# A two-layer decoder trunk with a top-2 mixture of experts on one core: how the overflow of an expert beyond 128 rows is computed and loaded, and how row tiles are routed

## The diff under test

- An overflow round uses split products like the others: ScalarE makes the high part and VectorE the low part of each of its six units, of its rows and of its activations, and TensorE runs three matmuls for each float32 one.
- The first two units of a round (`W_PAIR[0]` and `[1]`) now lie in memory of their own (`WOV`). They are loaded by GpSimd after the scatter of expert 12, in both layers and also where no round follows. The four others go where the experts' rows were (`WX`), loaded after the last expert's up product as before, now by GpSimd instead of ScalarE.
- The rows of round n+2 are gathered after the scatter of round n, and the first two units of round n+1 are loaded and split during round n, also where there is no such round. The read-back waits for them too.
- The choice of experts is made for each tile of rows by comparing all pairs of values (`choose`), and tiles 0 to 2 are done before the last tile's logits. The ranks of tiles 0 and 1 are summed ahead of the last transpose. What only the weights need comes after the first two gathers are released.
- The matmuls of the table of slots come after the first expert's gate product, and VectorE's marks for it after the low part of the first rows.
- The list of overflow rounds has one entry for each partition instead of one for each column.

```diff
         with ExitStack() as r3o:
             WOV = sb("WOV", [P, 2, UNIT], on=r3o)
+        with ExitStack() as r3l:
+            WOL = sb("WOL", [P, 2, UNIT], F32R, on=r3l)
...
-        W_PAIR = [WX[:, j, :] for j in range(4)] + [WOV[:, j, :] for j in range(2)]
+        W_PAIR = [WOV[:, j, :] for j in range(2)] + [WX[:, j, :] for j in range(4)]
+        W_LOW = [WOL[:, j, :] for j in range(2)] + [WXL[:, j, :] for j in range(4)]
...
+        HIGHS = {"w2": 5, "w3": 6, "w4": 7, "w5": 8, "a": 9, "x0": 10, "x1": 11, "w0": 12, "w1": 13}
+        LOWS = {"w2": 5, "w3": 6, "w4": 7, "a": 8, "w5": 9, "x0": 10, "x1": 11, "w0": 12, "w1": 13}
+        FIRST_HIGHS = {"w0": 1, "w1": 2, "x0": 3, "x1": 4}
+        FIRST_LOWS = {"w0": 1, "x0": 2, "x1": 3, "w1": 4}
+        def high_unit(layer, j):
+            return WH[:, (UP[layer] + (0, 1, 2, 3, 2, 3)[j]) % SPLIT, :] if j else WOH[:, :]
...
+                def ranks(t):
+                    pe.wait_ge(S["mask16_ready"], NT * layer + t + 1)
+                    for b in range(t):
+                        pe.matmul(ps[0][:, t * 16:(t + 1) * 16], ones_r, M[:, b, :], start=b == 0, stop=False)
+                    return pe.matmul(ps[0][:, t * 16:(t + 1) * 16], before_r, M[:, t, :], start=t == 0, stop=True)
+                pe.wait_ge(S["counting_ready"], 1)
+                ranks(0)
+                ranks(1)
                 transpose_rows(NT - 1)
                 logits(layer, n_norm, NT - 2)
                 logits(layer, n_norm, NT - 1)
-                pe.wait_ge(S["mask16_ready"], layer + 1)
...
+                ranks(2)
+                ranks(3).then_inc(S["rank_done"], 1)
...
                         gather_transposes(layer, 0, 0)
-                        slot_table(layer)
...
                             if isinstance(i, int):
+                                slot_table(layer)
                                 gather_transposes(layer, 1, 1)
...
+            def overflow_open(v):
+                pe.wait_ge(v["gathered"], 16)
+                extra_transposes(v)
+            def overflow_pe(n, v, layer):
+                pe.wait_ge(v["low"], 9 * n + FIRST_LOWS["x1"])
                 for j in range(4):
-                    pe.wait_ge(v[f"weights{j}"], 16 * n + 16)
+                    if j:
+                        pe.wait_ge(v["low"], 9 * n + (FIRST_LOWS["w1"], LOWS["w2"], LOWS["w3"])[j - 1])
                     for k in range(4):
-                        last = pe.matmul(ps[j // 2][:, :], XO[:, 4 * (j % 2) + k, :],
-                                         W_PAIR[j][:, k * 512:(k + 1) * 512],
-                                         start=j % 2 == 0 and k == 0, stop=j % 2 == 1 and k == 3)
+                        c = slice(k * 512, (k + 1) * 512)
+                        last = mm3(pe, ps[j // 2][:, :], XOH[:, 4 * (j % 2) + k, :], XOL[:, 4 * (j % 2) + k, :],
+                                   high_unit(layer, j)[:, c], W_LOW[j][:, c], j % 2 == 0 and k == 0,
+                                   j % 2 == 1 and k == 3)
                     last.then_inc(v["used"], 1)
+                pe.wait_ge(v["gathered"], 16 * n + 32)
+                extra_transposes(v)
                 pe.wait_ge(v["glu"], n + 1)
                 for k in range(4):
                     last = pe.transpose(ps[6][:, k * P:(k + 1) * P], AG[:, k * P:(k + 1) * P], ident)
                 last.then_inc(v["a_pe"], 1)
-                pe.wait_ge(v["a_copied"], n + 1)
                 for j in range(2):
-                    pe.wait_ge(v[f"weights{4 + j}"], 16 * n + 16)
+                    pe.wait_ge(v["low"], 9 * n + LOWS["a" if j == 0 else "w5"])
                     for k in range(4):
-                        last = pe.matmul(ps[2 + j][:, :], AO[:, k, :], W_PAIR[4 + j][:, k * 512:(k + 1) * 512],
-                                         start=k == 0, stop=k == 3)
+                        c = slice(k * 512, (k + 1) * 512)
+                        last = mm3(pe, ps[2 + j][:, :], ATH[:, k, :], ATL[:, k, :], high_unit(layer, 4 + j)[:, c],
+                                   W_LOW[4 + j][:, c], k == 0, k == 3)
                     last.then_inc(v["used"], 1)
...
+                        extra_high(OV[layer], layer, 0, 16)
+                        act.wait_ge(S["unit_used"], UP[layer] - 2)
+                        extra_high(OV[layer], layer, 1, 16)
                 moe_steps(act, layer, split, step)
-                overflow(act, layer, lambda n, v: overflow_act(n, v, layer))
-            def extra_count(layer):
-                act.wait_ge(S["extra_ready"], layer + 1)
-                return act.value_load(extra_i[0:1, 0, 0:1], min_val=0, max_val=EXTRA)
-            def load_units(n, v, js):
-                which, base = (2, 0) if js[0] < 4 else (3, 4)
-                at = slice(n, n + 1) if isinstance(n, int) else bass.ds(n, 1)
-                first = act.value_load(extra_i[0:1, which, at], min_val=0, max_val=UNITS - 1 - len(js))
-                for j in js:
-                    if not isinstance(n, int):
-                        act.wait_ge(v["used"], 6 * n + j - 5)
-                    act.dma_start(W_PAIR[j], weight_stream[bass.ds(first + (j - base + 1), 1)].rearrange("u p f -> p (u f)"))\
-                        .then_inc(v[f"weights{j}"], 16)
+                overflow(act, layer, lambda v: extra_rows(v, 1), lambda n, v: overflow_act(n, v, layer))
+            def extra_high(v, layer, j, loaded):
+                act.wait_ge(v[f"weights{j}"], loaded)
+                act.activation(high_unit(layer, j), W_PAIR[j], ACT.Copy).then_inc(v["high"], 1)
+            def extra_rows(v, first):
+                for half in range(2):
+                    act.wait_ge(v["x_pe"], first + half)
+                    act.activation(XOH[:, 4 * half:4 * half + 4, :],
+                                   ps[4 + half][:, :].rearrange("p (k s) -> p k s", k=4), ACT.Copy)\
+                        .then_inc(v["high"], 1)
             def overflow_act(n, v, layer):
...
+                extra_high(v, layer, 2, 16 * n + 16)
+                extra_high(v, layer, 3, 16 * n + 16)
                 act.wait_ge(v["used"], 6 * n + 2)
                 act.activation(SG[:, :], ps[0][:, :], ACT.Silu).then_inc(v["silu"], 1)
+                act.wait_ge(v["used"], 6 * n + 3)
+                extra_high(v, layer, 4, 16 * n + 16)
+                act.wait_ge(v["used"], 6 * n + 4)
+                extra_high(v, layer, 5, 16 * n + 16)
                 act.wait_ge(v["a_pe"], n + 1)
...
-                load_next((0, 1, 2, 3))
-                load_next((4, 5))
+                act.activation(ATH[:, :, :], ps[6][:, :].rearrange("p (k s) -> p k s", k=4), ACT.Copy)\
+                    .then_inc(v["high"], 1)
+                extra_rows(v, 2 * n + 3)
+                extra_high(v, layer, 0, 16 * n + 32)
+                extra_high(v, layer, 1, 16 * n + 32)
...
+            def choose(layer, t):
+                sets = [P, 5, 4, 4]
+                values = lg[:, t, :].rearrange("p (s e) -> p s e", s=5)
+                other, own = values.unsqueeze(2).broadcast_to(sets), values.unsqueeze(3).broadcast_to(sets)
+                dve.tensor_tensor(above, other, own, ALU.is_gt)
+                link(dve.tensor_tensor(equal, other, own, ALU.is_equal))
+                link(dve.tensor_tensor(equal, equal, earlier.unsqueeze(1).broadcast_to(sets), ALU.mult))
+                link(dve.tensor_tensor(above, above, equal, ALU.add))
+                link(dve.tensor_reduce(place_in_set[:, t, :, :], above, AX.X, ALU.add))
+                link(dve.tensor_scalar(r4[:, 2, t, :], place_in_set[:, t, 0, :], 0.0, None, ALU.is_equal))
+                dve.scalar_tensor_tensor(out=mask16[:, t, :].rearrange("p (g e) -> p g e", g=4),
+                                         in0=place_in_set[:, t, 1:5, :], scalar=2.0,
+                                         in1=r4[:, 2, t, :].unsqueeze(2).broadcast_to([P, 4, 4]),
+                                         op0=ALU.is_lt, op1=ALU.mult).then_inc(S["mask16_ready"], 1)
             def routed_block(layer, name, u0, m, n):
                 for t in range(NT):
...
                         split.to(MOE[layer])
                     if t == NT - 1:
                         low(n, t)
+                        logits_out(layer, m, t - 1)
+                    tile_rstd(m, t)
+                    rows(m, t)
+                    if 0 < t < NT - 1:
+                        logits_out(layer, m, t - 1)
+                    if t:
+                        choose(layer, t - 1)
+                    if t == 1:
                         split.to(MOE[layer] + 1)
-                    tile_rstd(m, t)
-                    if t < NT - 1:
-                        rows(m, t)
-                    if t:
-                        logits_out(layer, m, t - 1)
                     if t < NT - 1:
                         low(n, t)
                 logits_out(layer, m, NT - 1)
+                choose(layer, NT - 1)
...
-                top(group, 0, 2, 1)
...
```

(111 more changed lines are left out.)

132 lines of the change are left out of this document (49 added, 83 removed).

## The program it belongs to

```python
def hier_moe(h, w_rg, b_rg, w_re, b_re, w_gate, w_up, w_down):
    f32 = jnp.float32
    group_logits = (h @ w_rg + b_rg).astype(f32)
    group_probs = jax.nn.softmax(group_logits, axis=-1)
    g_idx = jnp.argmax(group_logits, axis=-1)
    g_w = jnp.take_along_axis(group_probs, g_idx[..., None], axis=-1)
    expert_logits = (jnp.einsum('bsd,dge->bsge', h, w_re) + b_re).astype(f32)
    in_group = jnp.take_along_axis(expert_logits, g_idx[..., None, None], axis=2)[:, :, 0, :]
    top_vals, top_idx = lax.top_k(in_group, MOE_TOP_K)
    top_w = jax.nn.softmax(top_vals, axis=-1) * g_w
    expert_id = g_idx[..., None] * MOE_EXPERTS_PER_GROUP + top_idx
    combine = jnp.sum(jax.nn.one_hot(expert_id, MOE_N_EXPERTS, dtype=f32) * top_w[..., None],
                      axis=-2).astype(h.dtype)

    def per_row(args):
        hb, cb = args
        a = jnp.einsum('sd,edf->sef', hb, w_gate)
        b = jnp.einsum('sd,edf->sef', hb, w_up)
        act = jax.nn.silu(a) * b * cb[:, :, None]
        return jnp.einsum('sef,efd->sd', act, w_down)

    return lax.map(per_row, (h, combine))

# in each layer
h = h + hier_moe(rms_norm(h, norm_ffn_g[i]), ...)      # 4 groups x 4 experts, FF = 512
h = h + per_layer_embedding(rms_norm(h, norm_ple_g[i]), p[i], ple_w_up[i], ple_w_gate[i])
```

## Where the time went without the edit

| what | value |
|---|---|
| time, median of 3 runs | 1380.12 us |
| the profiled execution, time / span | 1380.72 us / 1378.9 us |
| TensorE busy (matmul) | 1306.6 us, 95% |
| VectorE busy | 916.9 us, 66% |
| ScalarE busy | 766.7 us, 56% |
| GpSimd busy | 214.8 us, 16% |
| mean granted TensorE clock | 0.972 |
| high part of a unit, ScalarE (L364) | mean 1918 ns |
| low part of a unit, VectorE (L376) | mean 2288 ns |
| what the DMA queues moved in the page's slices of the two expert loops | 352 to 396 GB/s |
| one unit from issue to landing, median | 7.1 us |

### Profiler output for the unedited kernel

How to read it: one execution, slowest core, us unless ns; L and a number is a source line. 1 busy time by engine, 2 the same in 40 slices (tenths; PEclk the granted TensorE clock), 3 DMA queues, 4 the chain that set the end, 5 groups by cost and what they waited for, 6 DMA issues and landing times.

```text
span 1378.9 us, 16693 instructions
## 1 busy us (share of the span) xinstructions
PE 1306.6 (95%) x5973; PEld 1059.9 (77%) x5973; DVE 916.9 (66%) x1000; ACT 766.7 (56%) x863; POOL 214.8 (16%) x181
## 2 busy tenths in 40 slices
PE   6999999689999999989999999996899999998997
PEld 5778778678888888778888888886788888884476
DVE  5553354689899999676136744447988999992065
ACT  5734344357777788666337222233677778772164
POOL 0000000113432231200000000002224333321010
PEclk9999999689999999999999999996999999999999
DMA  8221122369999999843223213224899999998431
GB/s 323 92 92 61 62 92 95 123 228 352 377 382 383 384 380 381 318 171 119 99 85 122 92 62 124 77 103 137 311 387 396 370 383 372 368 361 337 176 122 62
DMA packets 53883, 308.84 MB, mean 224 GB/s; under 512 B 10712, under 2 KB 11040, under 8 KB 21312
## 3 DMA queue, kind: packets, MB, share of 16 engines
q1 hardware_dynamic: 37008, 260.13, 49.5%
q0 software_dynamic: 15088, 35.34, 7.0%
q10 hardware_dynamic: 1728, 12.58, 2.2%
HBM read 302.77 MB, written 24.12 MB: 237 GB/s over the span
## 4 chain that ended last, share of the span: by engine, by line
PE 84%; DVE 5%; ACT 4%; DMA 4%; issue 2%; ACTq 0%; SPq 0%; POOL 0%; DVEq 0%; POOLq 0%
PE bank L290 24%; PE bank L292 24%; PE bank L291 23%; PE bank L485 2%; PE bank L745 2%; DMA raw<-in_weight_stream 2%; PE bank L819 2%; ACT WH L364 1%; PE bank L831 1%; PE bank L894 1%; PE bank L614 1%; DMA WX<-in_weight_stream 1%; PE bank L784 1%; PE bank L622 1%; DVE WL L376 1%
## 5 line engine op out<-in xcount | busy, mean ns | idle before, releaser
L376 DVE TENSOR_TENSOR WL<-raw,WH 128x2048 fp32r<-128x2048 f32 x216 | 490.9, 2288 | 70.8 <-ACT WH L364 69.0
L290 PE MATMUL bank<-WH,XTH 128*128 128x512 f32 x1216 | 491.0, 404 | 11.0 <-DVE WL L376 8.2
L364 ACT ACTIVATE WH<-raw 128x2048 fp32r<-128x2048 f32 x216 | 412.7, 1918 | 151.0 <-DMA raw<-in_weight_stream 96.6
L292 PE MATMUL bank<-WH,XTL 128*128 128x512 f32 x1216 | 479.4, 394 | 0.0
L291 PE MATMUL bank<-WL,XTH 128*128 128x512 f32 x1216 | 478.9, 394 | 0.0
L290 PEld LDWEIGHTS bank<-WH,XTH 128*128 128x128 f32 x1216 | 231.4, 190 | 59.5 <-DVE WL L376 9.0
L292 PEld LDWEIGHTS bank<-WH,XTL 128*128 128x128 f32 x1216 | 231.4, 190 | 50.2
L291 PEld LDWEIGHTS bank<-WL,XTH 128*128 128x128 f32 x1216 | 232.0, 191 | 46.6
L380 DVE SCALAR_TENSOR_TENSOR WL<-raw,gain_cols,WH 128x512 fp32r<-128x512 f32 x96 | 65.0, 746 | 87.2 <-ACT WH L370 87.2
L290 PE MATMUL bank<-WH,ATH 128*128 128x512 f32 x256 | 103.6, 405 | 2.9 <-DVE ATL L1707 2.9
L292 PE MATMUL bank<-WH,ATL 128*128 128x512 f32 x256 | 101.1, 395 | 0.0
(11 more groups left out here) (261 smaller groups left out, 1336.1 us busy)
## 6 DMA issues: line engine op xcount, KB each, us to landing
raw<-in_weight_stream SPq DMA_DIRECT2D x242, 1024.0 KB, 7.1
WX<-in_weight_stream ACTq DMA_DIRECT2D x8, 1024.0 KB, 9.5
Y<-y POOLq DMA_DIRECT2D x12, 512.0 KB, 6.3
hn<-HN POOLq DMA_DIRECT2D x8, 512.0 KB, 2.9
WOV<-in_weight_stream ACTq DMA_DIRECT2D x4, 1024.0 KB, 14.7
H<-in_x SPq DMA_DIRECT2D x4, 512.0 KB, 9.8
gain<-in_gains POOLq DMA_DIRECT2D x4, 512.0 KB, 5.0
HN<-y POOLq DMA_DIRECT2D x4, 512.0 KB, 10.0
```

The lines of the kernel that those rows point to most:

```text
L290: pe.matmul(dst, ah, bh, start=start, stop=False)
L292: return pe.matmul(dst, al, bh, start=False, stop=stop)
L364: last = self.eng.activation(WH[:, ss, :], raw[:, rs, :], ACT.Copy)
L376: last = self.eng.tensor_tensor(WL[:, rs, :], raw[:, rs, :], WH[:, ss, :], ALU.subtract)
```

## A guess before measuring

The prediction saw VectorE's chain before each layer's first expert and TensorE's wait for units in layer 1's two overflow rounds as limits; 9 + 7 - 2.5, about 14 us saved, gave 1366 us, range 1357 to 1374.

## Measured

New time over old: 0.9955, so close to no change.

The changed kernel takes 1376.01 us (median of 9 runs, 1371.66 to 1378.00); the kernel before, timed beside it, 1381.36 us (9 runs, 1378.25 to 1385.76). The ratio is 0.9955, 95% interval 0.9938 to 0.9972: 5 to 6 us faster, where 14 were forecast.

The account below looks back on a forecast made before the run.

Parts of the forecast that it names:

- routing, its first term: Ahead of each layer's first expert: choosing experts tile by tile and moving the slot table saves 4.5 us a layer, 9 in all.
- the rounds: Layer 1's two overflow rounds: the second should end near 1296 instead of 1305.5 us, some 9 us sooner.
- the end of layer 1: After the rounds: about 2 us are lost again because the read-back also waits for a gather that nobody needs.
- the early loads: End of each layer's experts: 2 MB more on busy DMA queues cost 1 to 1.5 us a layer, 2.5 together.
- The choice of the last tile: VectorE before the first expert: 4.6 us for all four tiles becomes 1.5 us after the last logits; with less ranking, 3.5 saved.
- the slot table's 1.55 us: Before each layer's first expert: 1.55 us leave the chain for a stretch where TensorE later waits for ScalarE.
- the time of a round: Layer 1's overflow: with split products and six low parts, 21 us from round to round where it was 25.
- TensorE stands 12.6 us waiting for their units: Layer 1's two overflow rounds: TensorE was taken to wait 12.6 us for the rounds' weight units.
- about 6 us sooner: Start of layer 1's overflow rounds: with two units there early, TensorE starts about 6 us sooner.
- The rival: Both layers: early and needless units delay stream and scatters 5 us, splitting holds rounds at 27; near 1384 us; slower 0.04.

## Afterwards

### Why the prediction was right or wrong

The direction was right; the size was not: 14 us forecast, 5 to 6 measured (1376.0 against 1381.4 us, ratio 0.9955), outside the range given; measured a second time the ratio was 0.9974, about 4 us.

**Main cause.** The new code does useful things worth some 16 us and then work for overflow rounds that do not exist, which costs about 10. With that work alone taken out (no early units in layer 0, where no round follows; nothing gathered, loaded or split after the last round; program code for two rounds instead of seven) the kernel took 1366.6 us beside 1382.8 for the kernel before (ratio 0.989, interval 0.985 to 0.993). In the traces the largest gain is one that the prediction did not have, and routing, its first term, is nearly nothing. By stages, before against the change's two profiles: list of rounds -8.3 us; the expert loops of both layers together, from the second expert's gated product (VectorE's multiplication of SG into AG) to the last expert's copy to Y, +4.7 and +6.1; routing with its neighbours about -3 in one profile and -0.4 in the other; the stretch from that copy in layer 1 through both rounds to the weighted sum of the experts' results -0.7 and +0.5. Term by term, in us of gain, forecast and found: routing 9 and about 1; the list of rounds 0 and 8; the rounds 9 and 5; the end of layer 1 -2 and -5; the early loads -2.5 and -5. That makes 13.5 and about 4.

**Routing, "4.5 us for each layer, 9 in all": wrong.** The choice of the last tile fell from 4.6 to 1.6 us as forecast, and the first gather moved 3.0 to 4.0 us nearer to the last tile. But the kernel with routing alone took 1379.8 us against 1380.8, ratio 0.9992 (0.9977 to 1.0008). Two steps failed. First, the slot table's 1.55 us in the chain were not there to be saved: they had filled a wait for the low part of the gathered rows. With the table moved away TensorE idles 1.41 us there, and the table's 0.97 us come later, in a stretch where TensorE was to wait for ScalarE and does not wait at all. I took a share of the chain for a cost, without asking what TensorE would wait for next. Second, the work moved ahead of the last tile was counted as free. It makes the row tiles' stage 0.8 to 1.1 us longer in every pass, and 2.4 to 2.7 in 6 of 14; in each of these six, and in none of the others, the granted clock fell to 0.50 (1.2 GHz) for 3.4 us.

**The list of rounds: missed.** It was described among the changes and got no term in the sum. Eight operations of 0.62 us became three of about 0.3, between a gated product and a low part that TensorE was waiting for, 4.0 and 4.2 us in the kernel before. VectorE's stretch shrank from 8.2 to 4.1 us and the next expert came 4.2 us sooner in each layer. The kernel with routing alone, which keeps the old list, also keeps the 17.6 us from the first expert's gated product to the second's, which are 13.5 in the change.

**The two rounds, "9 us sooner": the time of a round held, the earlier start did not.** A round takes 21.2 to 22.8 us from gated product to gated product, where 21 was forecast, against 25.6 before. The step that failed is "TensorE stands 12.6 us waiting for their units", and with it the start "about 6 us sooner". 12.6 us is how long a load took in the chain of waits; TensorE was busy with the last expert for most of it and idled 1.9 us before the first round and 0.9 in it. In the change the first round's products begin 2.6 us after the last expert's copy, where it was 2.8: the units are there, but TensorE waits 1.8 us for the low part of the rows. The first round's gated product came 2.5 us sooner after that copy in the change's two profiles. In two other kernels with the same rounds it came 1.0 sooner; there the granted clock was at 0.50 for 3.4 us during these products. From the last expert's copy to the last round's copy that is 52.8 us before and 47.3 and 47.9 in the change: 5, not 9.

**"About 2 us go again" at the end: wrong, the term is 5 net.** From the last scatter to the read-back of the experts' results it is 9.8 and 10.0 us, against 2.9. The gather that nobody needs was forecast, and its landing at 1300.9 us instead of the scatter's at 1296.9 is the larger part; the jump over the code of the rounds that are not run, 2.5 us, was not. Not gathering takes 2.2 off, code for two rounds 2.5, and without both, and without the unneeded loads and splits, it is 3.0. What softens it is that before the change the weighted sum waited for the low parts of the next units, 7.9 us after the read-back instead of 5.8 to 6.1. From the last round's copy to the weighted sum (timed by its second operation, here and above) it is 12.2 us before and 17.1 and 17.6 in the change.

**The early loads, "1 to 1.5 us a layer": the mechanism held, the price was too low.** The last experts of each loop take 3.4 to 5 us longer (46.0 and 46.7 before, 50.1 to 51.0 after). In layer 0, loading without splitting leaves it at 50.3; without the loads it is 45.3. The kernel before could have told it: its 16 DMA engines are busy all the time there, and 2 MB take about 5 us at 383 to 428 GB/s. Of these about 4.3 came through, with a stretch of 3.4 us at a granted clock of 0.50 in each loop end with the loads and none without. The forecast gave no reason for its lower price. The rival had this half right; its other half, rounds of 27 us, did not come.

What stays open: the list of rounds was not put back alone, its 4.2 us a layer rest on the traces of the kernels with and without it; the early loads of layer 1 were not moved to another time. Why the clock falls in some passes of the tile stage and not in others is not shown. The stages by trace are one execution each, and executions of one kernel spread over 6 to 10 us.

### What to carry to other kernels

Work for a case that may not come (a load one step ahead, a gather for the next round) is cheap only where its engine and its queue are idle: put it behind the same branch as the case, above all at the end, where everything waits for the last piece. In the chain of waits, ask of every piece that is to be moved away what the engine would wait for in its place; a small matmul group may be filling a wait. A load of 12.6 us in the chain is not an engine's wait of 12.6 us: read the engine's own idle time, here 2.8. And price the small operations too: a list built from wide rows on VectorE between two steps that TensorE waits for gave more here, 8.3 us, than the whole new routing, about 1.

### What the runs showed of the hardware that was not expected

- A jump over nested code that is not run took GpSimd 2.50 to 2.67 us in four traces, each with an 8 KB instruction fetch within it, and 0.14 us where the skipped code was shorter.
- With the queues full, two 1 MB loads raised the rate from 383 to 428 GB/s and still slowed the stream beside them: the median time of a unit from issue to landing was 10.5 us in the changed kernel's window from 525 to 552 us and 7.4 us in that of the kernel without the unneeded work from 523 to 550.
- In each tile stage of 19.2 us (6 of 14) the granted clock fell to 0.50 (1.2 GHz) for 3.4 us in the middle of a row tile's matmuls, after a group of small ones, with TensorE busy; in those of 17.6 us it stood at 1.00 there. One and the same kernel showed both lengths, in its two layers or in two executions. Such a stretch costs about 1.6 us.
- All eleven loop ends with two more 1 MB loads on the full queues had one stretch of 3.4 us at a granted clock of 0.50, the five without them none.
